# The last feed-forward layer: where ScalarE evicts the second up block of the first step

**Profile.** How to read it: one execution, slowest core, us unless ns; L and a number is a source line. 1 busy time by engine, 2 the same in 40 slices (tenths; PEclk the granted TensorE clock), 3 DMA queues, 4 the chain that set the end, 5 groups by cost and what they waited for, 6 DMA issues and landing times.

```text
span 3539.1 us, 42654 instructions
## 1 busy us (share of the span) xinstructions
PE 3446.3 (97%) x15818; PEld 2815.7 (80%) x15818; DVE 1951.7 (55%) x2300; ACT 1619.9 (46%) x2068; POOL 285.7 (8%) x402
## 2 busy tenths in 40 slices
PE   8999999999999999999999999999989999999998
PEld 7788878888888787777878878888878778888886
DVE  4544475555555755566675545566534745555555
ACT  4544444444444355454444444455545644444443
POOL 0000000000000000002480003000460000000000
PEclk9999999999999999999999999999999999999999
DMA  7555566566556565456556547656544455556553
GB/s 230 167 170 175 178 186 189 180 192 194 183 187 198 156 185 153 128 177 175 184 176 198 188 154 228 198 178 184 167 143 140 152 175 187 188 189 189 189 188 122
DMA packets 335043, 630.09 MB, mean 178 GB/s; under 512 B 33228, under 2 KB 35504, under 8 KB 333376
## 3 DMA queue, kind: packets, MB, share of 16 engines
q1 hardware_dynamic: 330416, 611.59, 55.6%
q0 software_dynamic: 4496, 16.73, 1.6%
HBM read 624.86 MB, written 2.33 MB: 177 GB/s over the span
## 4 chain that ended last, share of the span: by engine, by line
PE 92%; POOL 3%; DVE 3%; ACT 1%; issue 1%; DMA 0%; SPq 0%; ACTq 0%; DVEq 0%
PE psum L257 28%; PE psum L259 27%; PE psum L258 27%; PE psum L311 3%; PE psum L471 1%; PE psum L473 1%; PE psum L472 1%; POOL big L1100 1%; POOL scratch L1102 1%; POOL scratch L1101 1%; DVE weights_lo L219 1%; PE psum L741 0%; ACT weights_hi L212 0%; PE psum L2683 0%; DVE x L1760 0%
## 5 line engine op out<-in xcount | busy, mean ns | idle before, releaser
L219 DVE TENSOR_TENSOR weights_lo<-weights_raw,weights_hi 128x1024 fp32r<-128x1024 f32 x1155 | 1429.1, 1250 | 1219.3 <-ACT weights_hi L212 1218.2
L212 ACT CAST weights_hi<-weights_raw 128x1024 fp32r<-128x1024 f32 x1155 | 1210.1, 1050 | 1710.1 <-PE psum L259 1688.6
L257 PE MATMUL psum<-weights_hi,act_hi 128*128 128x512 f32 x3112 | 1238.6, 398 | 10.2 <-DVE weights_lo L219 5.8
L259 PE MATMUL psum<-weights_hi,act_lo 128*128 128x512 f32 x3112 | 1216.2, 391 | 0.0
L258 PE MATMUL psum<-weights_lo,act_hi 128*128 128x512 f32 x3112 | 1214.4, 390 | 0.0
L257 PEld LDWEIGHTS psum<-weights_hi,act_hi 128*128 128x128 f32 x3112 | 586.0, 188 | 135.6 <-issue 16.4
L259 PEld LDWEIGHTS psum<-weights_hi,act_lo 128*128 128x128 f32 x3112 | 585.2, 188 | 125.5
L258 PEld LDWEIGHTS psum<-weights_lo,act_hi 128*128 128x128 f32 x3112 | 586.5, 188 | 115.5
L257 PE MATMUL psum<-weights_hi,hid_hi 128*128 128x512 f32 x1336 | 530.4, 397 | 3.3 <-DVE weights_lo L219 2.0
L259 PE MATMUL psum<-weights_hi,hid_lo 128*128 128x512 f32 x1336 | 520.8, 390 | 0.0
L258 PE MATMUL psum<-weights_lo,hid_hi 128*128 128x512 f32 x1336 | 520.6, 390 | 0.0
(11 more groups left out here) (389 smaller groups left out, 1750.5 us busy)
## 6 DMA issues: line engine op xcount, KB each, us to landing
weights_raw<-in_ffn_wgu SPq DMA_DIRECT2D x352, 512.0 KB, 4.3
weights_raw<-in_w_ff SPq DMA_DIRECT2D x256, 512.0 KB, 3.9
weights_raw<-in_ffn_wd SPq DMA_DIRECT2D x176, 512.0 KB, 3.8
weights_raw<-in_even_w_in SPq DMA_DIRECT2D x120, 512.0 KB, 3.6
weights_raw<-in_odd_w_in SPq DMA_DIRECT2D x64, 512.0 KB, 3.7
weights_raw<-in_w_in SPq DMA_DIRECT2D x64, 512.0 KB, 3.6
weights_raw<-in_odd_w_o SPq DMA_DIRECT2D x32, 512.0 KB, 3.8
weights_raw<-in_w_out SPq DMA_DIRECT2D x32, 512.0 KB, 3.8
```

Source lines behind the costliest of these rows:

```text
L212: nc.scalar.copy(w_hi[:, u % SPLIT_SLOTS, :size], raw[:, u % RAW_SLOTS, :size]).then_inc(hi_ready, 1)
L219: nc.vector.tensor_tensor(w_lo[:, u % SPLIT_SLOTS, :size], raw[:, u % RAW_SLOTS, :size], w_hi[:, u % SPLIT_SLOTS, :size].bitcast(F32), ALU ...
L257: nc.tensor.matmul(o, ah, wh, start=(k + j == 0), stop=False)
L259: last = nc.tensor.matmul(o, al, wh, start=False, stop=(k + j == kts - 1))
```

**Old kernel.**

| | before |
|---|---|
| median of 3 runs | 3538.91 us (3538.85 to 3539.88) |
| the profiled execution | 3540.97 us |
| its span | 3539.1 us |
| PE (TensorE) busy | 3446.3 us, 97% |
| DVE (VectorE) busy | 1951.7 us, 55% |
| ACT (ScalarE) busy | 1619.9 us, 46% |
| chain that ended last: share of PE | 92% |

**Reference program.**

```python
h = rmsnorm(x, norm_mlp_pre[l])
f = jnp.square(jax.nn.relu(h @ w_ff1[l])) @ w_ff2[l]
x = x + rmsnorm(f, norm_mlp_post[l])
```

**Change tried.** In the first step of the last feed-forward layer `step` no longer calls `second()` but returns it. The call of the next step passes it on to `block_split` of its first up block, which calls it between the fourth and the fifth of the eight units. For the other two layers the value passed on is `None`, and their instructions stay as they were. The other engines' programs are not touched.

```diff
-            def step(ch, last_second=None, also=None):
+            def step(ch, last_second=None, also=None, before=None):
...
                     c.stage(beside)
-                    block_split(unit_hi, act, c, KT_D, BLK)
+                    block_split(unit_hi, act, c, KT_D, BLK, before)
...
                 second = (lambda: take_block(end1, start + 1, BLK, None)) if which == 2 else None
                 if last_second is None:
-                    if second:
-                        second()
+                    return second
                 else:
...
-            step(0)
-            step(1, c.n["block"] - 1, ssm_first if which == 1 else None)
+            first_up = step(0)
+            step(1, c.n["block"] - 1, ssm_first if which == 1 else None, first_up)
```

**Forecast.** TensorE was taken to bound the kernel, except for one stop behind ScalarE's eviction. Thirteen matmul starts shrinking from 9.44 to 2.95 us save 6.5 us: 3538.9 - 6.5 = 3532.4 us, range 3530.8 to 3534.6.

**Effect.** Change in run time: -0.19%.

| | before | after |
|---|---|---|
| median of 22 runs | 3540.42 us (3538.82 to 3541.71) | 3533.72 us (3531.31 to 3535.38) |
| ratio after to before, 95% interval | | 0.9981 (0.9975 to 0.9987) |
| span of the profiled execution | 3539.1 us | 3532.5 us |
| PE busy | 3446.3 us | 3445.6 us |
| ACT busy | 1619.9 us | 1619.6 us |

The kernel became 6.7 us (0.19%) faster; by the interval the gain lies between 4.6 and 8.9 us (0.0013 and 0.0025 of 3540.42). TensorE and ScalarE do the same instructions as before; what is gone is one wait of TensorE and the slow matmuls right after it. The ratios in this document compare fast runs only; one run, of the ten with the eviction after two splits, took 4957.79 us at a mean granted clock of 0.653 and is left out of its ratio.

The account below looks back on a forecast made before the run.

Parts of the forecast that it names:

- the slow matmuls after it: TensorE after the stop at the second up block's end: lower rate for a while, second matmul 0.63 us against 0.39.
- nothing new waits: After the seam: TensorE needs the evicted block only near 2855, the fifth unit near 2858; eviction done near 2851.
- thirteen matmul starts: TensorE from 2846.90 to 2856.34, across the seam: 9.44 us should become 2.95 us, 6.5 us less, idle and restart together.
- Three splits: Next up block's first units: they fit into slots free long before 2846.90, so TensorE finds them ready.
- a fourth: Next up block's fourth split: needs the last slot released; the eviction of about 2.35 us follows it.
- The rival outcome: Eviction amid the splits delays fifth unit or transposes: two stops, slow restart each, 3545.4 us; slower by over 0.2%: 0.04.

**Why the prediction was right, and where it was off.**

The prediction said that TensorE bounds the kernel at this place and stops there once, because ScalarE's program put the eviction of the last up block ahead of the casts that TensorE needed next; that four splits ahead of the eviction remove the stop and the slow matmuls after it; that nothing new waits; and that this is worth 6.5 us.

**The main cause is the order on ScalarE.** With the eviction behind four casts of the next block the kernel took 3533.72 us instead of 3540.42. The measure below is a stretch of ScalarE's timeline, from the cast of the old block's last unit to the Relu eviction in the middle of the next step's second up block: 42.03 us before and 35.52 us after, 6.51 us less. The old order made a chain of accumulator done, eviction (2.35 us), cast (1.05 us) and subtraction (1.23 us), with TensorE idle for 4.88 us at its end. The change put casts into the 9.84 us in which ScalarE itself had waited for the accumulator. Two runs that moved only the eviction show that the casts behind it were what TensorE waited for. With one split (a cast and its subtraction) ahead of it, the eviction began 10.89 us behind the cast of the old block's last unit, just as in the old kernel, and the stop fell to 2.08 us. With two splits ahead it began 10.89 us behind that cast again, and the stop was gone, with the whole gain (35.53 us). The Trainium skill, in "PSUM — Partial Sum Buffer", section "Engine vs sequencer instructions", states that ScalarE's queue is strictly first in, first out; the timelines agree, in that no cast starts before an eviction that stands ahead of it in the program, through a wait of 9.84 us.

**The size.** The forecast said that the thirteen matmul starts around the seam would shrink from 9.44 to 2.95 us; they took 2.95 us, and the stretch lost 6.51 us. The sum had two parts that it didn't separate. Start to start, the stop cost 5.27 - 0.23 = 5.04 us (0.23 us is the interval at the full rate). The rest is the restart: the first twelve intervals between matmul starts took 2856.34 - 2852.17 = 4.17 us, where 2.72 us is the full rate, 1.45 us lost. When the old kernel was given 20 matmuls to do in the stop, real work resumed as late as before, but the stretch took 40.70 us, 1.33 us less, and the granted clock behind the stop was 1.00 instead of 0.50. So the slow restart belongs to TensorE's long idling and not to the rush of four casts and subtractions, which was there in both.

**Nothing new waits.** Three splits were forecast to be ready before the old block ended, and a fourth to wait for its last slot: the third cast began at 2844.55, 2.2 us ahead of the old block's last matmul, and the fourth at 2847.27, when TensorE released the slot. The eviction was forecast to end near 2851, the transposes to want it near 2855; it ended at 2850.66 (2849.51 + 1.15), and they started at 2855.18. The rival outcome was a late eviction that gives TensorE a second stop with a slow restart, some 6.5 us. It needs the eviction further back, and was priced too high: with the eviction after six splits it ended at 2856.05, TensorE waited 0.82 us ahead of the transposes, the granted clock stayed at 1.00, and the stretch took 36.57 us, 1.05 us more. Nor did the end of the program take anything back: the spans differ by 6.6 us.

**What was off** is the level, not the gain. The forecast of 3532.4 us subtracted 6.5 us from the three runs of before that were known then (median 3538.91 us). In 22 runs the same kernel has a median of 3540.42 us, and the kernel after 3533.72 us: a difference of 6.7 us. The starting value was 1.5 us low; the measured time lies 1.3 us above the forecast, inside the range, whose upper end was 2.2 us above the forecast. Single runs of the kernel after spread over 4.1 us (3531.31 to 3535.38), so the gain's size to a few tenths is read from the traced stretch and not from the total times.

Why so little in all: the change acts on one step of the program, and from 2835 us to the end the old kernel's trace shows this one wait of TensorE for another engine and no other. So there was one stop to remove out of a span of 3539.1 us.

**What to carry to other kernels.**

Where one engine both empties an accumulator (the eviction) and prepares the next block's operands, its program order decides whether the matmul engine finds work at the seam: put as many preparations ahead of the emptying as cover the emptying plus one preparation (here two units, 5.44 us of matmuls, were enough and one, 2.72 us, was not), and no more than leave it done before its reader. Look for such seams at the first turn of a loop, as here, which the steady body's order doesn't reach. Price a stop of TensorE by the matmul starts on both sides, not by its idle time alone: here 4.88 us idle cost 6.5 us, while 2.08 us idle cost 2.39 us.

**What the runs showed of the hardware.**

TensorE's timeline in the kernel before, behind the stop:

```profile
2853.16 0.63 PE L259 MATMUL psum<-weights_hi,act_lo 128*128 128x512 f32 x1
2853.59 0.63 PE L257 MATMUL psum<-weights_hi,act_hi 128*128 128x512 f32 x1
```

After a stop of 4.88 us TensorE's granted clock was 0.50 in the 2.6 us that followed, the lower of its two levels (1.2 of 2.4 GHz), and matmuls of 512 columns started 0.43 us apart (2853.16 to 2853.59) instead of 0.23. After a stop of 2.08 us, with one split ahead of the eviction, the granted clock was 1.00 and all but the first interval (0.33 us) were near the full rate. So in these traces, one execution of each kernel, the shorter stop cost 2.39 us in all (37.91 - 35.52), little more than its own length, and the longer one 1.45 us on top. With 20 matmuls whose result nobody reads issued in the long stop, the clock behind it was 1.00, which was worth 1.33 us by the trace; the total times (3538.61 against 3540.53 us, ratio 0.9984 to 1.0004) can't tell so little from nothing.

The Trainium skill, in "TensorE: Matmul & The Clock Gate", section "Wait — 56ns, not 53.3ns?", gives 426.7 ns from start to start for 512 columns at 1.2 GHz and 215.7 ns at 2.4 GHz. The trace agrees on the first (0.43 us); at the full clock it shows 2.72 / 12 = 0.227 us for these matmuls, and there the measurement decides.
